# Hybrid decoder step on one core: 32 weight blocks as three products of rounded parts and rests

## The chip, the cores and the metric

The kernel runs on one core of a Trainium2 chip. Its engines are TensorE (PE, the matrix multiplier), VectorE (DVE), ScalarE (ACT), GpSimd (POOL) and SyncE (SP, which here only issues DMAs). The metric is the device time of one execution in microseconds. Three runs of the kernel before gave 1707.65, 1708.34 and 1708.51 us, with a median of 1708.34 us.

## The reference, cut to what matters

One layer of a decoder, for 512 prompt tokens and 8 sequences of 4 sample tokens, 544 columns in all:

```
cq, ckv, kr, z, xbc, dt, mq, g = split(x @ w_in)          # g holds three gates
o_mla = latent attention: queries from cq, keys and values from ckv, kr
        (8 heads; the sample tokens read a paged cache of 2048 tokens each)
o_ssm = Mamba-2 state space branch from z, xbc, dt
o_mem = 4-head cross attention of mq into 256 memory tokens
m  = sig(gA)*(o_mla@WoA) + sig(gB)*(o_ssm@WoB) + sig(gM)*(o_mem@WoM)
x1 = LN(alpha*x + m @ w_out)
y  = LN(alpha*x1 + relu(x1@w_up+b_up)^2 @ w_down + b_down)
```

All inputs and outputs are float32. The outputs are y, the new cache rows (ckv, krope), the keys and values of the memory tokens (mem_k, mem_v), and the new states of the state space branch.

## The kernel before

Activations lie transposed: features on the 128 partitions, 544 tokens in the columns, a tensor of 1024 features as 8 chunks of 128 x 544. Weights come as a stream of blocks of 128 x 1024 (512 KB) through a ring of four slots; SP loads block n into its slot once block n - 3 has begun on PE. One block, used on 8 chunks, gives 128 output features: `project` (from L1727) issues 16 matmuls, two halves of 272 columns times 8 chunks, into one PSUM accumulator. In float32 every matmul stands as two records in the trace. Two accumulators, acc0 and acc1, alternate.

The stages follow one another: `dt`, `conv`, `ssm`, `mem_k`, `heads`, `sample`, `values` with `merge_a`, `merge_m`, `out`, and the feed-forward part `up`/`down`. From `merge_m` on the kernel already works with three products: `products` (from L1774) multiplies rounded weight by rounded input, rounded weight by the input's rest, and the weight's rest by the rounded input, all of type float32r, each standing as one record. ACT makes the rounded part (a Copy to float32r, L706) and POOL the rest (a subtraction, L523).

Around the change:

- `mem_k`: eight blocks on the 256 memory tokens. ACT copies the result into `mk` and sends it to the output; the stage overlaps the end of the latents on ACT and DVE.
- `heads` (PE from L2083): for each of 8 heads the scores (L2093, L2094), the next head's queries (L2045), one gate block of x (`project`, L1736), the turned probabilities (L2105), the first half of W_o_ssm on the branch output (`half_of_16(0)`, L2078), the values (L2112), the next head's keys and values (L2063, L2069), and the second half (`half_of_16(1)`). ACT does the exponentials, copies and the gate's tanh; DVE the maxima, the scaling and the gated product into MG.
- `sample` (PE from L2123): for each of 8 sequences the scores against 16 cached pages (L2129, L2133), one block of mq (`project`, L1736), the turned probabilities (L2146), one gate block whose two halves have the cached values between them (L2165), and one block of memory values (L2181). POOL loads the pages of the next sequence, 16 DMAs of 160 KB (L501); for each of four slots it waits until PE has used it (`keys_used`). PE waits for all four slots before it begins the scores. SP and ACT load the cached rows, 8 DMAs of 128 KB each (ACT at L946).
- Then SP loads the cached memory keys, four DMAs of 1 MB (L635), and behind them the first blocks of W_o_mla for `merge_a`, which PE uses at L1736 on `attended`, after the memory scores (L2195) and the values (L2236).

Each engine takes its instructions in the order written; waits are on semaphores. The transfers of one issuing engine's queue are served in the order of issue.

Of the kernel before, what the change touches and what calls it, by code (L numbers as in the profile page):

```python
# [3 lines left out]
P = 128  # L4
# [29 lines left out]
RING = 4  # L34
# [104 lines left out]
SPLIT_FROM = blocks_before("out") - MERGE_SPLIT  # L139

# [32 lines left out]
def program(nc, stream, x_t, mem_t, const, vec, conv_state, ssm_state, pages, ckv_rows, page_cols,  # L173
# [7 lines left out]
    with ExitStack() as ctx:  # L181
# [3 lines left out]
        ring = sb("ring", RING * BLOCK)  # L185
        cst = sb("cst", CW)
        vecs = sb("vecs", VW)
        xt = sb("xt", KC * T)
# [17 lines left out]
        with ExitStack() as rounded_work:  # L206
            rounded_work.enter_context(nc.sbuf_tensor("under_rounded", [P, (D_INNER // P + KC) * T + ROUNDED_AT], F))
            rounded = rounded_work.enter_context(nc.sbuf_tensor("rounded", [P, ROUNDED], R))

# [152 lines left out]
        mk = work[:, xdt_at:xdt_at + 8 * N_MEM].rearrange("p (c m) -> p c m", m=N_MEM)  # L362
# [38 lines left out]
        k.at = keys_at  # L401
        mem_slots = [k(2048) for _ in range(2)] + slot_b
# [42 lines left out]
        def _(pool):  # L445
# [81 lines left out]
            t.skip("rounded", 2 * KC)  # L527
# [21 lines left out]
        def _(sp):  # L549
# [3 lines left out]
            def load(n=1):  # L553
                for _ in range(n):
                    at = block_at.value()
                    s = at % RING
                    if at >= SPLIT_FROM + RING:
                        sp.wait_ge(sem["split_ready"], at - RING - SPLIT_FROM + 1)
# [59 lines left out]

            sp.wait_ge(sem["state_and_ids_loaded"], 2 * 16)
# [17 lines left out]
            load(2)  # L637
            for n in range(4):
                cached_mem(n)
            load(3)  # L640
# [17 lines left out]
        def _(act):  # L658
# [29 lines left out]
            def gain_bias(gain, bias, parts, rounded):  # L688
                for c, of in parts:
# [6 lines left out]
                    t.skip("biased")  # L696

# [74 lines left out]
            for g in range(GROUPS):  # L772
# [98 lines left out]
                t.skip("y_ready", 2)  # L871
            act.preload_act_table_set(LN_EXP)
# [6 lines left out]
            for i in range(KC):  # L879
                p = (i + 1) % 2  # L880
                act.wait_ge(sem[f"acc{p}_ready"], t.next(f"acc{p}_ready"))
                act.activation(mk[:, i, :], acc[p][:, 0, 0:N_MEM], ACT.Copy).then_inc(sem[f"acc{p}_free"], 1)
                t.skip(f"acc{p}_free")
                if i == 1:
# [6 lines left out]
            act.dma_start(o["mem_k"], mk).then_inc(sem["stored"], 16)  # L891
# [5 lines left out]
            act.activation(ckv_new, bank[3][0:NS, 0:KV_LORA], ACT.Copy).then_inc(sem["new_read"], 1)  # L897

# [21 lines left out]
            read_kv()  # L920
            for h in range(MLA_HEADS):
# [4 lines left out]
                if h < MLA_HEADS - 1:  # L926
                    read_q()
                read_gate(1, h)
# [7 lines left out]
                if h < MLA_HEADS - 1:  # L936
                    read_kv()

# [10 lines left out]
            cached_rows(0)  # L949
            act.wait_ge(sem["stored"], t.next("stored", 48))  # L950
            for b in range(DEC_BATCH):
# [12 lines left out]
                act.activation(s_w, s_diff, ACT.Exp, scale=A_SCALE).then_inc(sem["s_w_ready"], 1)  # L964
                act.wait_ge(sem["acc1_ready"], t.next("acc1_ready"))
# [29 lines left out]
            act.wait_ge(sem["mem_used"], 2 * DEC_BATCH)  # L995
            for c in range(KC):
# [12 lines left out]
            for c in range(KC):  # L1009
                act.wait_ge(sem["low_even"], t.next("low_even", KC + 1 if c == 0 else 1))  # L1010
# [36 lines left out]
        def _(dve):  # L1047
# [417 lines left out]
            variance(k_rstd, lambda half: acc[0][:, half, :], "ckv_summed", KV_LORA, "var_ready")  # L1465
            t.skip("var_ready", 2)
# [16 lines left out]
            dve.wait_ge(sem["stage_over"], t.next("stage_over"))  # L1483
            for j in range(2):
# [31 lines left out]
            read_q_lat(0)  # L1516
            for h in range(MLA_HEADS):
# [10 lines left out]
                for qb in range(NB):  # L1528
                    weights(prob[qb], stats[qb], "exp_ready", "prob_ready")
                if h < MLA_HEADS - 1:  # L1530
                    read_q_lat(h + 1)
                else:
# [3 lines left out]
                    queries(0)  # L1536
                t.skip("acc0_ready"), t.skip("acc0_free")
                dve.wait_ge(sem["acc0_free"], t.value("acc0_free"))
# [891 lines left out]
```

## Time and profile before

| | before |
|---|---|
| median of three runs | 1708.34 us |
| the profiled execution, its own time | 1711.24 us |
| span of the profiled execution | 1709.5 us |
| PE busy | 1666.8 us, 98% |
| PE share of the chain that ended last | 89% |
| DVE busy | 734.0 us, 43% |
| ACT busy | 412.8 us, 24% |
| POOL busy | 406.6 us, 24% |
| mean granted TensorE clock | 0.989 |
| DMA | 206.23 MB, mean 121 GB/s |

All times of the trace are counted from the start of the span. PE's matmul records overlap, since matmuls are pipelined: what a group costs is read from the start of its first to the start of what follows, not from the mean of one record. The heads lie at about 488 to 804 us, the sample turns at 804 to 1015 us, `merge_m` begins at 1130 us.

### The profile page before, as it was taken

What the parts mean: (1) busy time and instruction counts of PE and PEld (TensorE: products, weight loads), DVE (VectorE), ACT (ScalarE), POOL (GpSimd) and SP (SyncE); (2) the same over time, 40 slices, a digit from 0 to 9 for tenths busy, and PEclk for the clock granted to TensorE, in tenths of its full rate; (3) what the DMA queues carried; (4) which work ended last, traced back from release to release, by engine and by line L of the source; (5) the groups of instructions that cost most, each with busy time, mean ns of one, the idle gap of its engine ahead of it and who ended that gap; (6) DMA issues with size and microseconds to landing.
All of it is one profiled execution on the core that took longest, in us unless ns stands there. A gap on an engine that the chain in (4) does not pass through costs nothing.

```text
span 1709.5 us, 25873 instructions
## 1 busy us (share of the span) xinstructions
PE 1666.8 (98%) x10438; PEld 1411.1 (83%) x10438; DVE 734.0 (43%) x1302; ACT 412.8 (24%) x809; POOL 406.6 (24%) x344
## 2 busy tenths in 40 slices
PE   8999999999999999999999999999997999999995
PEld 6877787787877777787777777779997999999995
DVE  5567686774311111112122122343478761177334
ACT  2252434425221211111111110142225111111122
POOL 0041231314010000000333300014445333344432
PEclk9999999999999999999999999999998999999998
DMA  5425233252362121223777764432321322222211
GB/s 192 150 81 174 68 124 123 95 179 81 123 208 68 62 74 62 62 76 117 229 253 238 233 248 170 163 123 87 98 88 40 92 91 88 87 87 87 87 62 53
DMA packets 70409, 206.23 MB, mean 121 GB/s; under 512 B 10161, under 2 KB 26802, under 8 KB 65682
## 3 DMA queue, kind: packets, MB, share of 16 engines
q1 hardware_dynamic: 50384, 151.67, 27.0%
q10 hardware_dynamic: 13762, 31.93, 5.3%
q0 software_dynamic: 6144, 20.98, 4.0%
q8 instruction: 82, 1.34, 0.3%
q14 instruction: 37, 0.30, 0.1%
HBM read 189.68 MB, written 14.86 MB: 120 GB/s over the span
## 4 chain that ended last, share of the span: by engine, by line
PE 89%; DVE 6%; issue 2%; ACT 1%; DMA 1%; POOLq 0%; POOL 0%; SPq 0%; DVEq 0%; ACTq 0%
PE acc L1736 30%; PE acc L1776 29%; PE acc L2078 7%; PE acc L2045 3%; PE acc L2028 2%; PE acc L2181 1%; PE bank L2093 1%; PE bank L2112 1%; PE bank L2094 1%; PE bank L2133 1%; DVE work L1230 1%; PE bank L2195 1%; PE bank L2063 1%; PE bank L2069 1%; PE bank L2266 1%
## 5 line engine op out<-in xcount | busy, mean ns | idle before, releaser
L1736 PE MATMUL acc<-xt,ring 128*128 128x272 f32 x2272 | 543.2, 395 | 0.0
L1736 PEld LDWEIGHTS acc<-xt,ring 128*128 128x128 f32 x2272 | 425.7, 190 | 101.1 <-issue 17.6
L1776 PE MATMUL acc<-x_parts,f_parts 128*128 128x272 f32 x1408 | 221.0, 293 | 9.3 <-DVE x_parts L1157 6.1
L523 POOL TENSOR_TENSOR f_parts<-ring,f_parts 128x1024 fp32r<-128x1024 f32 x65 | 157.8, 2428 | 247.9 <-ACT f_parts L706 247.7
L1776 PEld LDWEIGHTS acc<-x_parts,f_parts 128*128 128x128 f32 x1408 | 197.5, 192 | 11.8 <-issue 6.0
L501 POOL DMA_DIRECT2D work<-in_page_cols x128 | 68.8, 538 | 464.8 <-PE bank L2133 367.7
L1776 PE MATMUL acc<-f_parts 128*128 128x272 f32 x1344 | 172.3, 289 | 0.0
L1776 PEld LDWEIGHTS acc<-f_parts 128*128 128x128 f32 x1344 | 170.4, 188 | 0.1
L706 ACT ACTIVATE f_parts<-ring 128x1024 fp32r<-128x1024 f32 x65 | 69.0, 1061 | 238.9 <-PE acc L1776 204.5
L2078 PE MATMUL acc<-branch,ring 128*128 128x272 f32 x512 | 120.0, 392 | 0.0
L2078 PEld LDWEIGHTS acc<-branch,ring 128*128 128x128 f32 x512 | 96.0, 190 | 18.8
L1699 DVE TENSOR_SCALAR f_parts<-attended 128x544 fp32r<-128x544 f32 x32 | 76.3, 2383 | 1.1
L1230 DVE SCALAR_TENSOR_TENSOR work<-work,vecs 128x600 f32<-128x600 f32 x72 | 68.5, 951 | 2.4
L1776 PE MATMUL acc<-f_parts,mg_parts 128*128 128x272 f32 x528 | 68.8, 289 | 0.0
L523 POOL TENSOR_TENSOR mg_parts<-ring,mg_parts 128x1024 fp32r<-128x1024 f32 x21 | 50.8, 2417 | 71.1 <-ACT mg_parts L706 71.1
L1776 PEld LDWEIGHTS acc<-f_parts,mg_parts 128*128 128x128 f32 x528 | 67.3, 188 | 0.2
L1736 PE MATMUL acc<-attended,ring 128*128 128x272 f32 x256 | 62.8, 405 | 0.5 <-DVE attended L1608 0.5
L1776 PE MATMUL acc<-x_parts,mg_parts 128*128 128x272 f32 x480 | 62.1, 289 | 0.6 <-DVE attended L1693 0.6
L1776 PEld LDWEIGHTS acc<-x_parts,mg_parts 128*128 128x128 f32 x480 | 61.0, 188 | 0.8 <-DVE attended L1693 0.8
L1736 PEld LDWEIGHTS acc<-attended,ring 128*128 128x128 f32 x256 | 49.9, 196 | 12.2 <-issue 1.2
L1683 DVE TENSOR_TENSOR xt<-xt,acc 128x544 f32<-128x544 f32 x11 | 7.9, 722 | 111.8 <-PE acc L1776 111.8
L471 POOL TENSOR_TENSOR work<-work 128x384 f32<-128x384 f32 x32 | 34.8, 1087 | 73.9 <-ACT work L800 73.9
(349 smaller groups left out, 2029.8 us busy)
## 6 DMA issues: line engine op xcount, KB each, us to landing
ring<-in_stream SPq DMA_DIRECT2D x216, 512.0 KB, 3.6
work<-in_page_cols POOLq DMA_DIRECT2D x128, 160.0 KB, 3.2
attended<-in_ssm_state ACTq DMA_DIRECT2D x8, 1024.0 KB, 6.2
work<-cum_rows SPq DMA_DIRECT2D x32, 256.0 KB, 4.5
out_ssm_s<-attended ACTq DMA_DIRECT2D x8, 1024.0 KB, 5.6
work<-in_ckv_rows ACTq DMA_DIRECT2D x64, 128.0 KB, 3.4
work<-in_ckv_rows SPq DMA_DIRECT2D x64, 128.0 KB, 3.0
work<-in_memk_cols SPq DMA_DIRECT2D x8, 1024.0 KB, 6.8
```

Of the source, the lines that this page charges most:

```text
L471: pool.tensor_tensor(r, r, C_[:, P:SEQ], MUL).then_inc(sem["c_scaled"], 1)
L501: pool.dma_start(keys[kq][:, i * KEYS_W:(i + 1) * KEYS_W], page_cols[p]).then_inc(sem[f"keys_in_slot{kq}"], 16)
L523: pool.tensor_tensor(lo, ring[:, s * BLOCK:(s + 1) * BLOCK], hi.bitcast(F), SUB).then_inc(sem["split_ready"], 1)
L706: act.activation(hi, ring[:, s * BLOCK:(s + 1) * BLOCK], ACT.Copy).then_inc(sem["hi_ready"], 1)
L1230: dve.scalar_tensor_tensor(out=c, in0=ext[j][:, i:i + CL], scalar=tap(i), in1=c, op0=MUL, op1=ADD).then_inc(sem[signal], 1)
L1699: dve.tensor_scalar(hi, q, 1.0, None, MUL).then_inc(sem["dve_step"], 1)
L1736: m = pe.matmul(acc[p][:, half, 0:width], w[:, k * P:(k + 1) * P], x(kk)[:, half * width:(half + 1) * width], start=kk == 0, stop=kk == n_ ...
L1776: m = pe.matmul(acc_half, w[:, k * P:(k + 1) * P], x[:, kk, of], start=kk == 0 and n == 0, stop=kk == last and n == 2)
L2028: m = pe.matmul(acc[p][:, 0, 0:N_MEM], w[:, k * P:(k + 1) * P], mem[:, k, :], start=k == 0, stop=k == KC - 1)
L2045: m = pe.matmul(acc[p][:, half, 0:HT], w[:, c * 256 + off:c * 256 + off + P], cq[:, c, half * HT:(half + 1) * HT], start=c == 0, stop=c == 2)
L2063: m = pe.matmul(bank[0][:, :], w[:, c * P:(c + 1) * P], ckv[:, c, 0:SEQ], start=c == 0, stop=c == 1)
L2078: m = pe.matmul(acc[1][:, half, 0:HT], w[:, k * P:(k + 1) * P], BR[:, kk, half * HT:(half + 1) * HT], start=kk == 0, stop=kk == 2 * KC - 1)
```

## The change

Thirty-two weight blocks are split in the heads and the sample turns: the gate block and the first half of W_o_ssm of each head, and the mq and gate blocks of each sequence. ACT rounds the block into one of two buffers (`W_HIGH`), DVE subtracts and puts the rest into the ring slot itself (`ring_low` lies over `ring`), and PE issues three products of 16 instead of 16 float32 matmuls. x and the first 8 chunks of the branch output are split once: the rests of x overwrite x (`x_low` lies over `xt`), so x is loaded again before `merge_m`. The rounded parts take the place of the memory tokens and of `mk`; the memory tokens are loaded again for the sample turns, and `mk` is read back from the output it was stored to. The scratch for dynamic DMAs is set to 4096 bytes.

```
+SPLIT_AT = [blocks_before("heads") + at for h in range(MLA_HEADS) for at in (
+    (5 * h + 3, 5 * h + 4) if h < MLA_HEADS - 1 else (5 * h + 2, 5 * h + 3))]
+SPLIT_AT += [blocks_before("sample") + 3 * b + i for b in range(DEC_BATCH) for i in range(2)]
...
+        ring_low = sb("ring_low", RING * BLOCK, R)
...
+        x_low = sb("x_low", KC * T, R)
+        high = sb("high", 2 * BLOCK + T, R)
...
-            t.skip("rounded", 2 * KC)
+            t.skip("rounded", 4 * KC), t.skip("hi_ready", HEAD_SPLIT), t.skip("split_ready", HEAD_SPLIT)
...
 # SP, behind the loads up to the second block of the sample turns
+            def begun_behind(at):
+                sp.wait_ge(sem["blocks_begun"], CREDIT["blocks_begun"] + at + 2)
+            begun_behind(SPLIT_AT[2 * MLA_HEADS - 1])
+            sp.dma_start(mem, mem_t).then_inc(sem["mem_loaded"], 16)
...
-                if n < 2:
+                if n == 0:
                     sp.wait_ge(sem["keys_used"], CREDIT["keys_used"] + 4 * DEC_BATCH)
+                elif n == 1:
+                    begun_behind(SPLIT_AT[HEAD_SPLIT - 1])
...
             load(2)
+            sp.wait_ge(sem["keys_used"], CREDIT["keys_used"] + 4 * DEC_BATCH)
+            sp.wait_ge(sem["stored"], 4 * 16)
+            sp.dma_start(mk, o["mem_k"]).then_inc(sem["mem_loaded"], 16)
             for n in range(4):
                 cached_mem(n)
+            sp.dma_start(X, x_t).then_inc(sem["x0_loaded"], 16)
             load(3)
...
 # ACT
+            def round_head_block(i):
+                at = SPLIT_AT[i]
+                s = at % RING
+                if i >= 2:
+                    act.wait_ge(sem["blocks_begun"], CREDIT["blocks_begun"] + SPLIT_AT[i - 2] + 2)
+                act.wait_ge(sem[f"weights_in_slot{s}"], 16 * loaded_before(at + 1, s))
+                act.activation(W_HIGH[i % 2], ring[:, s * BLOCK:(s + 1) * BLOCK], ACT.Copy).then_inc(sem["hi_ready"], 1)
...
+            round_chunks(XH, X, range(LATE_X))          # behind the last group's squares
...
+                if i == 4:
+                    act.wait_ge(sem["latents_ready"], 1)
+                    round_chunks(XH, X, range(LATE_X, KC))
+                if i in (5, 6):
+                    round_chunks(BH, BR, range(2 * i - 10, 2 * i - 8))
...
             act.activation(ckv_new, bank[3][0:NS, 0:KV_LORA], ACT.Copy).then_inc(sem["new_read"], 1)
+            round_chunks(BH, BR, range(4, KC))
...
             read_kv()
+            round_head_block(0)
             for h in range(MLA_HEADS):
...
                     read_q()
+                round_head_block(2 * h + 1)
                 read_gate(1, h)
...
                     read_kv()
+                round_head_block(2 * h + 2)
...
             cached_rows(0)
+            round_head_block(2 * MLA_HEADS + 1)
...
                 act.activation(s_w, s_diff, ACT.Exp, scale=A_SCALE).then_inc(sem["s_w_ready"], 1)
+                if b < DEC_BATCH - 1:
+                    round_head_block(2 * MLA_HEADS + 2 * b + 2)
...
                     cached_rows(b + 1)
+                    round_head_block(2 * MLA_HEADS + 2 * b + 3)
...
 # DVE
+            def rest_of_head_block(i):
+                s = SPLIT_AT[i] % RING
+                of = slice(s * BLOCK, (s + 1) * BLOCK)
+                dve.wait_ge(sem["hi_ready"], t.next("hi_ready"))
+                dve.tensor_tensor(ring_low[:, of], ring[:, of], W_HIGH[i % 2].bitcast(F), SUB).then_inc(sem["split_ready"], 1)
+            rest_of_chunks(XL, X, XH, range(LATE_X))
...
             read_q_lat(0)
+            rest_of_chunks(BL, BR, BH, range(4, KC))
+            rest_of_head_block(0)
...
                     weights(prob[qb], stats[qb], "exp_ready", "prob_ready")
+                rest_of_head_block(2 * h + 1)
...
+                rest_of_head_block(2 * h + 2)      # behind read_q_lat, before the gated product
...
+            rest_of_head_block(2 * MLA_HEADS + 1)
             for j in range(KC):
...
                 dve.wait_ge(sem["s_coef_ready"], t.next("s_coef_ready"))
+                if j < KC - 1:
+                    rest_of_head_block(2 * MLA_HEADS + 2 * j + 2)
...
                 dve.wait_ge(sem["mem_v_read"], t.next("mem_v_read"))
+                if j < KC - 1:
+                    rest_of_head_block(2 * MLA_HEADS + 2 * j + 3)
...
 # PE
+            def three_products(out, w_high, w_low, high_parts, low_parts, last, half, first_chunk=None):
+                of = halves[half]
+                for k in range(KC):
+                    if first_chunk and half == 0:
+                        pe.wait_ge(sem[first_chunk], t.next(first_chunk))
+                    for n, (w, x) in enumerate(((w_high, high_parts), (w_high, low_parts), (w_low, high_parts))):
+                        m = pe.matmul(out[:, half, 0:HT], w[:, k * P:(k + 1) * P], x[k][:, of],
+                                      start=k == 0 and n == 0, stop=last and k == KC - 1 and n == 2)
...
+            def project_split(p, first_chunk=None, between=None):
+                pe.wait_ge(sem[f"acc{p}_free"], t.next(f"acc{p}_free"))
+                w_high, w_low = next_split_block()
+                three_products(acc[p], w_high, w_low, XH, XL, True, 0, first_chunk)
+                if between:
+                    between()
+                m = three_products(acc[p], w_high, w_low, XH, XL, True, 1)
+                m.then_inc(sem[f"acc{p}_ready"], 1)
...
-                project(0, of_x)                    # heads
+                project_split(0, None if h else "low_even")
...
-                half_of_16(0)
+                first_of_16(h)
...
-                half_of_16(1)
+                second_of_16()
...
-                project(0, of_x)                    # sample turns
+                project_split(0)
...
-                project(1, of_x, between=cached_values)
+                project_split(1, between=cached_values)
...
+            pe.wait_ge(sem["mem_loaded"], 3 * 16)       # before the memory scores
...
-    nc = bacc.Bacc("TRN2", target_bir_lowering=False, num_devices=1)
+    nc = bacc.Bacc("TRN2", target_bir_lowering=False, num_devices=1, dynamic_dma_scratch_size=4096)
```

## Rows read from the trace of the kernel before

**Rows 1.** The page, busy time, share of the span and instructions.

```profile
PE 1666.8 (98%) x10438; PEld 1411.1 (83%) x10438; DVE 734.0 (43%) x1302; ACT 412.8 (24%) x809; POOL 406.6 (24%) x344
```

**Rows 2.** Waits of PE: who waited for whom, us in total, times, longest.

```profile
PE bank L2129 <- DMA work<-in_page_cols: 1.8, 1, 1.8
```

**Rows 3.** Timeline, one head: start, us, engine, line, operands, count.

```profile
570.86 7.50 PE L2078 MATMUL acc<-branch,ring 128*128 128x272 f32 x32
...
578.20 0.39 PE L2093 MATMUL bank<-work 128*128 128x128 f32 x2
...
588.38 7.58 PE L1736 MATMUL acc<-xt,ring 128*128 128x272 f32 x32
...
595.79 1.25 PE L2105 MATMUL bank<-cst,work 128*128 128x128 f32 x10
```

**Rows 4.** Timeline, feed-forward stage, three blocks of three products each.

```profile
1337.15 6.20 PE L1776 MATMUL acc<-x_parts,mg_parts 128*128 128x272 f32 x48
...
1355.27 6.20 PE L1776 MATMUL acc<-x_parts,mg_parts 128*128 128x272 f32 x48
```

**Rows 5.** Groups by line, shapes apart: busy us, mean ns, idle before.

```profile
L706 ACT ACTIVATE f_parts<-ring 128x1024 fp32r<-128x1024 f32 x65 | 69.0, 1061 | 238.9 <-PE acc L1776 204.5 <-issue 34.2
...
L1653 DVE TENSOR_TENSOR m_low<-branch,m_low 128x544 fp32r<-128x544 f32 x8 | 5.2, 720 | 0.7 <-ACT m_low L1005 0.7
```

**Rows 6.** Timeline of PE, fifth sample turn, scores to scores.

```profile
907.95 1.08 PE L2129 MATMUL bank<-work 128*32 128x256 f32 x16
...
910.85 7.60 PE L1736 MATMUL acc<-xt,ring 128*128 128x272 f32 x32
918.29 0.60 PE L2146 MATMUL bank<-cst,work 128*128 128x128 f32 x4
...
933.91 0.42 PE L2129 MATMUL bank<-work 128*32 128x256 f32 x4
```

**Rows 7.** Timeline of POOL, same turn, first and last of 16 page loads.

```profile
911.39 0.54 POOL L501 DMA_DIRECT2D work<-in_page_cols  x1 [7.85 <-PE bank L2133]
...
928.67 0.54 POOL L501 DMA_DIRECT2D work<-in_page_cols  x1 [0.61 <-issue]
```

**Rows 8.** Line 501, window 928.6:928.7, the last of these loads alone.

```profile
DMA to landing us min/median/max: 3.6/3.6/3.6
```

**Rows 9.** Timeline, seventh to eighth sample turn: a POOL load, then PE's scores.

```profile
967.00 0.55 POOL L501 DMA_DIRECT2D work<-in_page_cols  x1 [3.15 <-issue]
...
987.70 1.08 PE L2129 MATMUL bank<-work 128*32 128x256 f32 x16 [1.80 <-DMA work<-in_page_cols]
...
988.57 3.51 PE L2133 MATMUL bank<-work 128*32 128x512 f32 x16
```

**Rows 10.** Windows: busy us (x) of PE, PEld, DVE, ACT, POOL; PEclk, DMA, GB/s.

```profile
988.80:992.10 3.30, 3.30 (x22) 1.04 (x14) 0.00 (x0) 0.00 (x0) 0.00 (x0) 0.50 0.85 280
```

**Rows 11.** Timeline, ACT and DVE at the start of the fifth sample turn.

```profile
904.80 7.98 ACTq L946 DMA_DIRECT2D work<-in_ckv_rows  x8
...
911.04 0.18 DVE L1546 TENSOR_TENSOR work<-bank,cst 32x32 f32<-32x32 f32 x1 [1.99 <-PE bank L2139]
...
912.37 0.15 DVE L1556 TENSOR_SCALAR work<-work 128x1 f32<-128x1 f32 x1
...
912.83 0.69 ACT L953 ACTIVATE work<-bank,work 128x512 f32<-128x512 f32 x1 [7.99 <-DVE work L1556]
```

**Rows 12.** Timeline, end of the sample turns, the first merge_a block.

```profile
1011.68 10.79 SPq L563 DMA_DIRECT2D ring<-in_stream  x3
...
1016.43 0.35 ACTq L975 DMA_DIRECT2D out_mem_v<-work  x1
...
1024.79 10.03 PE L1736 MATMUL acc<-attended,ring 128*128 128x272 f32 x32 [0.52 <-DVE attended L1608]
```

**Rows 13.** Windows, columns as above: the 1 MB memory keys being loaded.

```profile
1006.00:1010.00 4.00, 4.00 (x33) 2.61 (x26) 0.48 (x1) 0.00 (x0) 0.00 (x0) 1.00 1.01 426
```

**Rows 14.** Line 635, window 1060:1064, one 1 MB load on an idle queue.

```profile
DMA to landing us min/median/max: 4.7/4.7/4.7
```

More of the change, by code:

```diff
@@ L400, in program @@
         assert k.at <= after_heads
-        k.at = keys_at
-        mem_slots = [k(2048) for _ in range(2)] + slot_b
+        mem_slots = [work[:, at:at + 2048] for at in (keys_at + 8 * N_MEM, xdt_at)] + slot_b
         slot_k = [a.rearrange("p (c m) -> p c m", m=N_MEM) for a in mem_slots]
@@ L696, in gain_bias, with round_chunks @@
                     t.skip("biased")
+            def round_head_block(i):
[5 more added lines that the diff above has]
+                act.activation(W_HIGH[i % 2], ring[:, s * BLOCK:(s + 1) * BLOCK], ACT.Copy).then_inc(sem["hi_ready"], 1)
+                t.skip("hi_ready")
+            def round_chunks(high_parts, whole, cs):
+                for c in cs:
+                    act.activation(high_parts[c], whole[:, c, :], ACT.Copy).then_inc(sem["rounded"], 1)
             def split_block(i):
@@ L1465, in _, with rest_of_chunks @@
             variance(k_rstd, lambda half: acc[0][:, half, :], "ckv_summed", KV_LORA, "var_ready")
+            def rest_of_chunks(low, whole, high_parts, cs):
+                for c in cs:
+                    dve.wait_ge(sem["rounded"], t.next("rounded"))
+                    dve.tensor_tensor(low[c], whole[:, c, :], high_parts[c].bitcast(F), SUB).then_inc(sem["low_even"], 1)
+            def rest_of_head_block(i):
[4 more added lines that the diff above has]
+            rest_of_chunks(XL, X, XH, range(LATE_X))
             t.skip("var_ready", 2)
@@ L1483, in _ @@
             dve.wait_ge(sem["stage_over"], t.next("stage_over"))
+            rest_of_chunks(XL, X, XH, range(LATE_X, KC))
+            rest_of_chunks(BL, BR, BH, range(4))
             for j in range(2):
@@ L1740, in project, with next_split_block @@
                                 m.then_inc(sem["blocks_begun"], 1)
+                m.then_inc(sem[f"acc{p}_ready"], 1)
[7 more added lines that the diff above has]
+                                      start=k == 0 and n == 0, stop=last and k == KC - 1 and n == 2)
+                        if half == 0 and k == 0 and n == 0:
+                            m.then_inc(sem["blocks_begun"], 1)
+                return m
+            def next_split_block():
+                s, i = (used.next() - 1) % RING, t.value("split_ready")
+                t.skip(f"weights_in_slot{s}", 16)
+                pe.wait_ge(sem["split_ready"], t.next("split_ready"))
+                return W_HIGH[i % 2], ring_low[:, s * BLOCK:(s + 1) * BLOCK]
+            def project_split(p, first_chunk=None, between=None):
[5 more added lines that the diff above has]
+                m = three_products(acc[p], w_high, w_low, XH, XL, True, 1)
                 m.then_inc(sem[f"acc{p}_ready"], 1)
@@ L2071, in keys_values, with first_of_16, second_of_16 @@
                 m.then_inc(sem["v_ready"], 1)
-            def half_of_16(b):
+            def first_of_16(h):
+                w_high, w_low = next_split_block()
+                for half in range(2):
+                    three_products(acc[1], w_high, w_low, BH, BL, False, half, None if h else "low_even")
+            def second_of_16():
                 w = next_block()
@@ L2276, in _ @@
                     cached_mem_values((5, 6, 7))
+            pe.wait_ge(sem["x0_loaded"], 32 + 16)
             project(0, of_x)
```

44 lines of the change are left out of this document (32 added, 12 removed).

## The prediction

> **What bounds the kernel now.** I read the page first: PE is busy for 98% of the span [rows 1], so a change counts where it shortens or stops PE. The list of PE's waits is next: in the whole sample stage there is one wait worth the name, 1.8 us for the cached pages before the eighth turn [rows 2]. Then the timelines, stage by stage, since the change touches two stages with different neighbours. In a head, PE goes from one block into the next without a gap [rows 3]. In a sample turn it does so too, 25.96 us from scores to scores (933.91 - 907.95) [rows 6], but beside it POOL issues the pages of the next turn, 16 loads one after another, for nearly the whole turn [rows 7]. The reader should see there how little room is left once PE gets shorter. Six of the seven intervals between scores are like this one; the seventh is 27.83 us, since POOL stood still for 3.15 us before one load [rows 9].
>
> **What a block gains.** A float32 block takes 578.20 - 570.86 = 7.34 us (half of W_o_ssm) and 595.79 - 588.38 = 7.41 us (gate) [rows 3], the mq block 918.29 - 910.85 = 7.44 us [rows 6]. A block as three products takes (1355.27 - 1337.15) / 3 = 6.04 us where nothing stops PE [rows 4]; 48 instead of 16 matmuls are in it, and their weight loads. So 1.30, 1.37 and 1.40 us are saved.
>
> **Heads.** 8 x (1.37 + 1.30) = 21.4 us. Each head adds two roundings on ACT of 1.06 us and two subtractions on DVE; the 544-column one takes 0.72 us [rows 5], and for 1024 columns I estimate 1.2 us. The rest of the first W_o_ssm half is queued on DVE behind the scaling of the probabilities, which PE also waits for, and done about 1.2 us later; PE has the end of the gate block and ten transposes before it needs it. The rest of the next gate block is made during the keys, values and second W_o_ssm half, over 10 us. Both are hidden by PE's other blocks; uncovered, each would cost up to 1.2 us a head, 19 us in all. At the first head ACT rounds four chunks (an estimate by width from [rows 5]: 0.6 us each) ahead of the copy of the queries, under PE's own query matmuls: between 0 and 2.4 us, and I take 0.3, because most of that cover is left. The roundings and rests in front of the heads stand beside the eight mem_k blocks on engines that mostly wait for PE there: 0.
>
> **Sample turns.** PE alone would save 2 x 1.40 = 2.8 us and reach the next scores after 23.16 us. The pages don't follow. From the scores at 907.95 the first load is issued at 911.39, when PE has used a slot, the last at 928.67, and it lands 3.6 us later, at 932.27 [rows 6 to 8]: 24.3 us, of which the change shortens nothing, as PE frees the first slot in the same unchanged scores. These rows stand for six undisturbed intervals; in the other five the difference is 23.8 to 24.3. With 0.1 us to wake up, an interval becomes about 24.35 us, and PE waits some 1.2 us in each. So each of six intervals gains 1.6 us, not 2.8: 9.7 us. Bounds: 0 (if the loads take longer at the higher rate) and 16.8 (if they land over a microsecond sooner). The seventh interval is set by POOL already, pause included: 0. The last turn loads no pages: 2.8 us.
>
> A second loop is nearly as long. ACT issues eight row loads for 7.98 us and only then makes the exponentials, at 912.83; DVE made the maxima from 911.04 to 912.52 [rows 11]. Now a rounding (1.06) follows the row loads on ACT, and DVE waits for it and subtracts (1.2) before it gets to the maxima. In old times: 912.83 + 1.06 + 1.2 + 1.5 for the maxima + 1.1 for the exponentials = 917.7. PE needs them when the mq block ends, at 910.85 + 6.04 = 916.9, or 918.1 with the 1.2 us that it waits for pages. So the wait for pages covers it; without it, this chain would take 0.8 us a turn.
>
> A wait has a second price. After the 1.80 us wait at the eighth turn [rows 9] the granted clock was 0.50, the 1.2 GHz level, from 988.8 to 992.1 [rows 10], and the scores took at least 988.57 + 3.51 - 987.70 = 4.4 us where the ordinary turn needs 2.9 to the mq block [rows 6]: some 1.6 us lost, with the few small matmuls behind. The added waits are shorter, so I charge this for one of six turns: 1.6 us. Bounds: none and all six.
>
> **Behind the sample turns.** SP used to issue four 1 MB loads of memory keys before the last memory-value block began, and the first W_o_mla block at 1011.68, when it had begun [rows 12]. Now mk and one key load go early, and three key loads wait for that same moment, followed by x (128 x 4352 floats, 2.23 MB), and then the W_o_mla block. That is 3.15 + 2.23 + 0.52 = 5.90 MB in order in one queue. At the 426 GB/s reached there [rows 13] it takes 13.9 us, plus the 2.2 us by which a single 1 MB load exceeds that rate (4.7 - 2.5) [rows 14]: it lands at 1027.8 in old times. PE asks for it at 1024.79 [rows 12], with work between that the change leaves alone. So PE stalls for 3.0 us; the 1 MB store of mem_v that ACT issues at 1016.43 shares the engines and could add 2.5. I take 4.0, between 0 and 6.5; it was covered before because 2.2 MB less stood in the way. The reload of the memory tokens is issued when the last head's second W_o_ssm half begins, ahead of SP's first row loads, and has that half, the scores and two blocks of the first turn in front of its use: 0; without that cover the 4.7 us of such a load.
>
> **Sum.** Profiled execution 1711.24 (span 1709.5 and 1.74 around it) - 21.4 + 0.3 - 9.7 - 2.8 + 1.6 + 4.0 = 1683.2 us. The median of the runs shown is 2.9 us below the profiled one: 1680.3, so 1680 us.
>
> **Rivals.**
>
> A, pages don't bind: all 32 blocks show, 8 x (2.67 + 2.8) = 43.8 us, and with 0.3 and 4.0 lost the time is 1668.8 us; 1664.8 without the last stall. For it: PE waited once only. Against it: in the six undisturbed intervals the loads land only 1.6 to 2.1 us before the scores, and PE would gain 2.8. Chance 0.09.
>
> B, the clock falls at every turn. The wait of 1.2 us returns in each, and after the one wait that the trace has, the clock was at the low level; then the scores take 1.6 us longer, the slots are freed later, and the interval is 24.35 + 1.6 = 26.0, no gain in six intervals: 1680.3 + 9.7 - 1.6 = 1688.4 us. Against it: it needs 1.2 us to do what 1.8 did. Chance 0.20. The Trainium skill speaks for it, "TensorE: Matmul & The Clock Gate", section "HAM oscillation — how this bites in real kernels": a loop in which each pass waits for a DMA starts each pass at the low clock. The trace agrees for the one wait that it has; no other turn waits.
>
> C, slower: POOL's ring of page loads. The change cuts the scratch for dynamic DMAs to 4096 bytes. A load lands about 3.6 us after issue and the next is issued 1.15 us after it [rows 7, 8], so three or four must be in flight; from the point where only two fit, a load takes about (3.6 + 0.5) / 2 = 2.1 us instead of 1.15, an interval 24.3 + 15 x 0.95 = 38.6 us, and seven of them cost 14.2 x 7 = 99 us over the forecast: about 1780 us. Against it: no row shows POOL held back by a ring, and none shows what the old scratch held. Chance 0.04. The Trainium skill, "SBUF — State Buffer", section "SBUF size: 192, 224, or 256?", says that this scratch is where the software DMA's descriptors stand; with the 16-byte descriptors and the nine per engine of "DMA: Bandwidth & Descriptors", section "The descriptor swizzle", my estimate is 256 / 9 = 28 loads, and C would not happen. No run here shows it.
>
> D, the change doesn't do what it says: in these stages, with other operands and more DMA beside them, the products take no less than float32. Then only 0.3 + 4.0 is left, 1712.6 us, slower by 0.25%. Against it: rows 4 are the same shape on the same engine. Chance 0.03.
>
> **How the numbers follow.** My forecast has 0.60, with its own range from 1672 to 1689; 0.04 is left for waits on ACT or DVE in the heads that I have not seen. A reaches down to 1665, B up to 1689, and an uncovered subtraction in half the heads' blocks to about 1694. The range from 1665 to 1694 leaves out C, D and part of the last 0.04. A measurement of this kernel tells apart about 0.2%, 3.4 us. Faster: 0.60 + 0.09 + 0.20 + half of the unseen = 0.91; the same 0.03 (unseen, and some of D); slower 0.06 (C, most of D).
>
> **What would show it.** Right: 36.6 us from head to head; six intervals of 24.2 to 24.6 us between scores, each with a PE wait of about 1.2 us on the pages; POOL's loads still 1.15 us apart; a wait of 3 to 6 us before the first merge_a block on the ring's DMA; full clock in most turns. Intervals near 23.2 show A, intervals near 26 with clock 0.50 in the scores B, loads 2 us apart C, blocks over 7 us D. The forecast fails most simply if the heads are not 2.7 us shorter each, because DVE or ACT hands over a block late.

## The result and the profile after

The changed kernel takes 1700.57 us (median of 6 runs, 1696.59 to 1701.75) beside 1708.51 us for the kernel before on the same chip (6 runs): ratio 0.9946, 95% interval 0.9932 to 0.9959. It is faster by 0.5%, 7.9 us, where 28 us were forecast, and lies outside the range of 1665 to 1694 us. The profiled execution took 1697.17 us with a span of 1694.5.

The spans of the two traces, cut at PE's first scores of a head and of a sample turn (us), show where the forecast holds:

| stretch | before | forecast | after |
|---|---|---|---|
| start to the first head's scores | 499.6 | 499.9 | 500.3 |
| head to head | 39.25 | 36.6 | 36.72 |
| start to the first sample's scores | 804.1 | 783.0 | 784.6 |
| seven intervals between sample scores | 183.6 | 175.5 | 185.1 |
| eighth scores to the end | 721.8 | 723.0 | 724.9 |
| span | 1709.5 | 1681.5 | 1694.5 |

So 19.5 us came in ahead of the sample turns and nothing more after that: the sample turns as a whole became longer, though 14 of their blocks inside these intervals became shorter. The page of after, first the busy times (they answer to [rows 1]), then a group of section 5, the new subtractions on DVE:

```profile
PE 1630.6 (96%) x10950; PEld 1412.6 (83%) x10950; DVE 781.0 (46%) x1350; ACT 453.2 (27%) x857; POOL 406.8 (24%) x344
...
L1538 DVE TENSOR_TENSOR ring_low<-ring,high 128x1024 fp32r<-128x1024 f32 x32 | 39.2, 1224 | 86.5 <-ACT high L738 86.3
```

PE is busy for 36.2 us less, and the kernel is only 15 us shorter by the span. The rest is nearly all waiting. The list of its waits (who waited for whom, us in total, times, longest), against [rows 2]:

```profile
PE bank L2247 <- DMA work<-in_page_cols: 14.5, 7, 2.8
PE acc L1824 <- DMA ring<-in_stream: 7.8, 1, 7.8
```

The heads first. The timeline of PE, scores, gate block, transposes and the next head's scores (start, us, engine, line, operands), against [rows 3]:

```profile
573.84 0.38 PE L2211 MATMUL bank<-work 128*128 128x128 f32 x2
...
584.02 0.37 PE L1837 MATMUL acc<-work_high,high 128*128 128x272 f32 x1
...
590.19 0.60 PE L2223 MATMUL bank<-cst,work 128*128 128x128 f32 x4
...
610.56 0.38 PE L2211 MATMUL bank<-work 128*128 128x128 f32 x2
```

A head takes 36.72 us, and the block of three products 590.19 - 584.02 = 6.17 us. The list of waits has no wait of PE for a rounding or a rest in the heads.

Now two sample turns, PE (answers to [rows 6, 9]). The first begins after a wait of 1.75 us, the second after one of 2.79:

```profile
862.02 1.08 PE L2247 MATMUL bank<-work 128*32 128x256 f32 x16 [1.75 <-DMA work<-in_page_cols]
862.89 1.93 PE L2251 MATMUL bank<-work 128*32 128x512 f32 x16
...
864.89 0.39 PE L1837 MATMUL acc<-work_high,high 128*128 128x272 f32 x1
...
871.06 0.60 PE L2264 MATMUL bank<-cst,work 128*128 128x128 f32 x4
...
888.30 1.94 PE L2247 MATMUL bank<-work 128*32 128x256 f32 x16 [2.79 <-DMA work<-in_page_cols]
889.98 2.43 PE L2251 MATMUL bank<-work 128*32 128x512 f32 x16
...
892.50 0.39 PE L1837 MATMUL acc<-work_high,high 128*128 128x272 f32 x1
```

And POOL in the same turns: the first load of each, and in the first turn also the two loads around its longest step and the last one (answers to [rows 7]):

```profile
865.43 0.54 POOL L524 DMA_DIRECT2D work<-in_page_cols  x1 [6.79 <-PE bank L2251]
...
878.10 0.54 POOL L524 DMA_DIRECT2D work<-in_page_cols  x1 [0.61 <-issue]
879.75 0.54 POOL L524 DMA_DIRECT2D work<-in_page_cols  x1 [1.11 <-issue]
...
883.49 0.54 POOL L524 DMA_DIRECT2D work<-in_page_cols  x1 [0.61 <-issue]
...
893.04 0.54 POOL L524 DMA_DIRECT2D work<-in_page_cols  x1 [9.01 <-PE bank L2251]
```

The load of 883.49 alone, from issue to landing (answers to [rows 8]):

```profile
DMA to landing us min/median/max: 4.7/4.7/4.7
```

The windows after the waits (busy us of PE, PEld, DVE, ACT, POOL; then the granted clock, the DMA share and GB/s), against [rows 10]. The first four follow waits of 2.19, 2.79, 1.87 and 2.28 us, the last two the waits of 1.42 and 1.75; 942.2 to 945.6, after 2.17 us, is at 0.50 too:

```profile
836.40:839.80 3.40, 3.40 (x23) 1.30 (x16) 1.10 (x1) 1.06 (x1) 0.00 (x0) 0.50 0.82 265
887.60:891.00 3.40, 2.70 (x24) 1.32 (x28) 0.00 (x0) 0.97 (x1) 0.00 (x0) 0.50 0.96 337
914.90:918.30 3.40, 3.33 (x24) 1.34 (x28) 0.00 (x0) 0.11 (x1) 0.00 (x0) 0.50 0.88 251
969.50:972.90 3.40, 3.25 (x24) 1.34 (x28) 0.00 (x0) 0.69 (x1) 0.00 (x0) 0.50 0.84 262
...
809.50:812.90 3.40, 3.38 (x42) 1.94 (x43) 0.00 (x0) 0.00 (x0) 0.00 (x0) 1.00 0.85 237
862.00:865.40 3.40, 3.38 (x42) 1.94 (x43) 0.00 (x0) 0.31 (x1) 0.00 (x0) 1.00 0.90 284
```

This is the loop that the forecast missed, in one reading. After five of the seven waits the clock is at 0.50, the 1.2 GHz level. The scores then take 892.50 - 888.30 = 4.20 us instead of 864.89 - 862.02 = 2.87. POOL's first load waits for the slot that these scores free (L2251), so it starts 893.04 - 888.30 = 4.74 us after them instead of 865.43 - 862.02 = 3.41. PE finishes late by as much as the pages do, finds the same wait again at the next scores, and the clock falls again. The intervals are 24.94, 25.68, 26.82, 26.28, 26.66, 27.30 and 27.38 us.

Last, the first merge_a block (answers to [rows 12]): SP's queue with the last three memory keys, x and the next three weight blocks, ACT's store of mem_v, and PE. Then the landings, by the view of the line: x, and the first of the three weight blocks, which PE waits for:

```profile
991.06 1.29 SPq L665 DMA_DIRECT2D work<-in_memk_cols  x3
992.39 0.74 SPq L673 DMA_DIRECT2D xt<-in_x_t  x1
993.17 8.68 SPq L586 DMA_DIRECT2D ring<-in_stream  x3
```

```profile
995.81 0.36 ACTq L1036 DMA_DIRECT2D out_mem_v<-work  x1
```

```profile
1010.90 9.04 PE L1824 MATMUL acc<-attended,ring 128*128 128x272 f32 x32 [7.84 <-DMA ring<-in_stream]
```

```profile
DMA to landing us min/median/max: 17.1/17.1/17.1
```

```profile
DMA to landing us min/median/max: 17.6/17.6/17.6
```

### The profile page after: what moved, and what is told of

Read it like the earlier page. It is cut to its first block, busy times and chain, and to the rows that moved or that the text cites. A ratio compares the mean times of both kernels' runs of the same rounds, so it can differ in the third digit from the quotient of the medians.

```text
span 1694.5 us, 27030 instructions
## 1 busy us (share of the span) xinstructions
PE 1630.6 (96%) x10950; PEld 1412.6 (83%) x10950; DVE 781.0 (46%) x1350; ACT 453.2 (27%) x857; POOL 406.8 (24%) x344
## 4 chain that ended last, share of the span: by engine, by line
PE 80%; DVE 6%; issue 5%; DMA 4%; POOLq 2%; ACT 1%; POOL 1%; SPq 0%; DVEq 0%; ACTq 0%
PE acc L1891 29%; PE acc L1824 21%; PE acc L1837 7%; PE acc L2197 3%; PE acc L2160 3%; POOLq L519 2%; DMA work<-in_page_cols 2%; PE acc L2143 2%; POOL work L524 1%; PE bank L2251 1%; DMA ring<-in_stream 1%; PE bank L2211 1%; PE bank L2230 1%; PE bank L2212 1%; DVE work L1292 1%
## 5 line engine op out<-in xcount | busy, mean ns | idle before, releaser
L1824 PE MATMUL acc<-xt,ring 128*128 128x272 f32 x1504 | 358.9, 395 | 0.0
L1824 PEld LDWEIGHTS acc<-xt,ring 128*128 128x128 f32 x1504 | 282.4, 190 | 67.7 <-issue 12.0
L1837 PE MATMUL acc<-work_high,high 128*128 128x272 f32 x464 | 138.5, 299 | 0.0
L1837 PE MATMUL acc<-work_high,ring_low 128*128 128x272 f32 x464 | 133.9, 289 | 0.0
L1837 PE MATMUL acc<-x_low,high 128*128 128x272 f32 x384 | 110.8, 289 | 0.0
L1837 PEld LDWEIGHTS acc<-work_high,high 128*128 128x128 f32 x464 | 87.4, 188 | 5.7 <-issue 5.3
L1837 PEld LDWEIGHTS acc<-work_high,ring_low 128*128 128x128 f32 x464 | 87.7, 189 | 0.0
L1538 DVE TENSOR_TENSOR ring_low<-ring,high 128x1024 fp32r<-128x1024 f32 x32 | 39.2, 1224 | 86.5 <-ACT high L738 86.3
L1837 PEld LDWEIGHTS acc<-x_low,high 128*128 128x128 f32 x384 | 72.9, 190 | 0.2 <-issue 0.2
```

The costliest lines, as they stand in the source:

```text
L1538: dve.tensor_tensor(ring_low[:, of], ring[:, of], W_HIGH[i % 2].bitcast(F), SUB).then_inc(sem["split_ready"], 1)
L1824: m = pe.matmul(acc[p][:, half, 0:width], w[:, k * P:(k + 1) * P], x(kk)[:, half * width:(half + 1) * width], start=kk == 0, stop=kk == n_ ...
L1837: m = pe.matmul(out[:, half, 0:HT], w[:, k * P:(k + 1) * P], x[k][:, of], start=k == 0 and n == 0, stop=last and k == KC - 1 and n == 2)
```

## The experiments

Ratios are to the kernel before on the same chip, with a 95% interval. The kernel before takes 1708.51 us beside the changed kernel, 1708.36 beside four of the experiments (small ring, heads alone, fillers, SP's page loads) and 1708.30 beside the other four, so times are also compared with each other directly.

**The small ring by itself (rival C).** The kernel before with the change's smaller scratch and nothing else:

```diff
-nc = bacc.Bacc("TRN2", target_bir_lowering=False, num_devices=1)
+nc = bacc.Bacc("TRN2", target_bir_lowering=False, num_devices=1, dynamic_dma_scratch_size=4096)
```

> The kernel before with the scratch for dynamic DMAs set to 4096 bytes, and nothing else. Theory (the sample turns lost their gain to the clock and to pages that land later, the ring has no part): the time of the kernel before within 0.2% (1705 to 1712 us), page loads 1.15 us apart, the last one of a turn landing after 3.0 to 3.6 us, intervals of 25.96 us. Rival (the smaller ring makes the loads slower): steps of 1.65 us within a turn or last landings of 4 us and more, and PE waits on the pages in more than one turn.

Measured: 1707.25 us (10 runs) beside 1708.36, ratio 0.9988 (0.9978 to 0.9997). POOL in one turn, and the landings of all its loads in the sample stage:

```profile
896.59 0.54 POOL L501 DMA_DIRECT2D work<-in_page_cols  x1 [0.61 <-issue]
897.74 0.54 POOL L501 DMA_DIRECT2D work<-in_page_cols  x1 [0.61 <-issue]
899.38 0.54 POOL L501 DMA_DIRECT2D work<-in_page_cols  x1 [1.11 <-issue]
```

```profile
DMA to landing us min/median/max: 2.4/3.3/5.7
```

In the kernel before the landings are 2.4/3.2/5.3 us. Rival C is refuted: the loads stay 1.15 us apart and PE never waits for pages. But the expectation that all of them do is missed by one step: in every turn one step is 899.38 - 897.74 = 1.64 us. It comes with the smaller scratch, as this kernel has no other edit, and it is in the changed kernel too (878.10 to 879.75 there). It costs POOL half a microsecond a turn, which the kernel before has room for. In the changed kernel, where PE waits for the pages, it lengthens the turn; that kernel was not run with the old scratch, so this price is read from the steps only. In exchange the pause of 3.15 us in one turn [rows 9] and PE's 1.8 us wait [rows 2] are gone here, and all seven intervals are 25.96 us, which agrees with the 1.1 us gained. Why the pause went was not tested.

**The heads alone.** The 16 sample blocks are float32 again, and x is loaded again before the sample turns instead of behind them. Core of the edit against the changed kernel:

```diff
-SPLIT_AT += [blocks_before("sample") + 3 * b + i for b in range(DEC_BATCH) for i in range(2)]
...
+            sp.dma_start(X, x_t).then_inc(sem["x0_loaded"], 16)   # ahead of cached_rows(0)
...
-            sp.dma_start(X, x_t).then_inc(sem["x0_loaded"], 16)   # behind the memory keys
...
-                project_split(0)
+                project(0, of_x)
...
-                project_split(1, between=cached_values)
+                project(1, of_x, between=cached_values)
```

> The change in the heads alone: the 16 blocks of the sample turns are float32 again, and x is loaded again before the sample turns instead of behind them. Theory (the heads gain what was forecast, the sample turns and what follows them lose): heads 36.7 us apart, sample intervals 25.96 us again, no long wait before the first merge_a block; 1708.5 - 20 = 1688 us (1685 to 1692), faster than the whole change. Rival (the heads gain only at the cost of later stages): 1696 us or more.

Measured: 1686.46 us (4 runs), ratio 0.988 (0.986 to 0.990). Half of the change is worth 22 us, 14 us more than the whole. Two scores in succession:

```profile
836.80 1.08 PE L2237 MATMUL bank<-work 128*32 128x256 f32 x16
...
862.76 1.08 PE L2237 MATMUL bank<-work 128*32 128x256 f32 x16
```

They are 25.96 us apart, as before, six times of seven (26.64 once), and the list of PE's waits has neither the pages nor the weight ring. So the loss belongs to the sample half of the change, x included, and the heads give what was forecast. The smaller scratch is in this kernel too.

**The clock by itself (rival B).** Two products of the identity with the latents, into a bank whose content is not read, stand ahead of PE's wait for the pages from the second turn on. They add work to PE and take nothing off the pages:

```diff
+                for _ in range(2 if b else 0):
+                    pe.matmul(bank[2][:, :], C("ident"), ckv[:, 0, 0:SEQ], start=True, stop=True)
```

> The changed kernel with two more 512-column float32 matmuls (0.94 us each by the trace of before) in front of each wait for the pages from the second turn on; their product goes to a bank that nobody reads. Theory (the low clock after the wait makes the scores slower, slots are freed later, so it lengthens the loop itself): granted clock 1.0 in the scores of nearly all turns, the first page load 3.4 us after the scores' start in each, intervals of about 25.6 us against 26.4, some 5 us faster than the changed kernel although PE does 13 us more: 1695 us (1692 to 1698). Rival (pages set the interval whatever the clock does, since PE waits anyhow): intervals of 26.4 us, 1700 us or more.

Measured: 1692.67 us (4 runs), ratio 0.9905 (0.9888 to 0.9921): 7.9 us faster than the changed kernel, with some 13 us more work on PE. The turns' window, the waits, and in one turn PE's scores and POOL's first load:

```profile
784.00:962.00 178.00, 174.63 (x1527) 141.96 (x1526) 55.24 (x172) 36.55 (x70) 59.60 (x111) 1.00 0.79 248
```

```profile
PE bank L2249 <- DMA work<-in_page_cols: 4.1, 6, 1.3
```

```profile
888.38 1.08 PE L2249 MATMUL bank<-work 128*32 128x256 f32 x16 [0.23 <-DMA work<-in_page_cols]
...
891.80 0.54 POOL L524 DMA_DIRECT2D work<-in_page_cols  x1 [6.85 <-PE bank L2253]
```

The clock stays at 1.00, the first load starts 3.41 to 3.44 us after the scores in every turn, and the mean interval is 25.85 us: 0.25 above the 25.6 that the theory expected. So the clock is shown as one cause. By medians it is worth 7.9 us, by the seven intervals of the two profiled executions 4.1 (181.0 against 185.1). Something else keeps the pages late by a little.

**What makes the last pages land late.** In the run above, from the second sample on, each of the 16 row loads of a turn is cut to 8 of its 256 columns:

```diff
-                        sp.dma_start(rows[kq][:, g * KV_LORA:(g + 1) * KV_LORA],
-                                     ckv_rows[page]).then_inc(sem[f"rows_in_slot{kq}"], 16)
+                        n = 8 if b else KV_LORA
+                        sp.dma_start(rows[kq][:, g * KV_LORA:g * KV_LORA + n],
+                                     ckv_rows[page][:, 0:n]).then_inc(sem[f"rows_in_slot{kq}"], 16)
...   # and the same for ACT's eight
```

> The kernel with two filler products before each wait for pages (clock kept up), and from the second sample on each of the 16 row loads of a turn carries 8 of its columns only, in the same place of each queue; the rows of the first sample stand in for the rest, so the samples' results are not the reference's. Theory (the last page loads land late, after 3.6 to 5.2 us instead of 3.0 to 3.6, because the next sample's row loads now run beside them): the last landings fall to 2.5 to 3.6 us, the turns from 25.85 us on average to 25.0 to 25.3, and the time from 1692.7 to about 1688 us. Rival (the weight blocks or the page loads themselves make them late): landings of 3.6 to 5 us as before, turns of 25.8 us, 1692 us.

Measured: 1687.16 us (4 runs), ratio 0.9875 (0.986 to 0.989), 5.5 us below the filled kernel. The last load of the fifth turn, issued at 909.60 in the filled kernel and at 906.83 here, by the view of its line in each:

```profile
DMA to landing us min/median/max: 5.2/5.2/5.2
```

```profile
DMA to landing us min/median/max: 2.6/2.6/2.6
```

Over the seven turns the last landings are 3.6 to 5.2 us there and 2.6 to 3.6 here. No pages are waited for, and all turns are 25.2 us, PE's own work with the two fillers. So the row loads that run beside the last pages make them late. The change had moved them there: in the fourth turn of before the first row loads of SP and ACT are issued at 900.43 and 904.80, beside a last page load at 903.01; in the same turn of after at 878.55 and 882.28, beside 883.49. Against the last pages SP's start 2.4 us earlier, ACT's 3.0; in the first six turns these are 2.2 to 2.4 and 2.7 to 3.0.

**The pages made faster.** SP, on a queue of its own, issues the four loads of the last page slot from the second turn on, and POOL only twelve:

```diff
-                for kq in range(4):
+                for kq in range(4 if b == 0 else 3):
...
+            def last_keys(b):
+                sp.wait_ge(sem["keys_used"], b * 4 + 4)
+                for g in range(4):
...
+                    sp.dma_start(keys[3][:, g * KEYS_W:(g + 1) * KEYS_W],
+                                 page_cols[page]).then_inc(sem["cum_stored"], 16)
...
-                load(3 if b < DEC_BATCH - 1 else 1)
+                load(2 if b < DEC_BATCH - 1 else 1)
+                if b < DEC_BATCH - 1:
+                    last_keys(b + 1)
+                    load()
...   # and PE's wait for the fourth slot on SP's loads
```

> The changed kernel with the four page loads of the fourth slot issued by SP instead of POOL from the second turn on, so POOL issues 12. Theory (POOL's chain of 16 loads is the loop): the last page lands 20 us or less after the scores' start, no wait of PE on pages, no low clock in the scores; then the second loop (row loads, rounding, rest, maxima, exponentials) sets some 24.0 us: 1700.6 - 7 x 2.4 = 1684 us (1679 to 1689). Rival (the DMA engines are the limit, whoever issues): intervals of 25.5 us or more with PE still waiting for pages, 1695 us or more.

Measured: 1680.43 us (4 runs), ratio 0.9833 (0.9817 to 0.985): 20 us faster than the changed kernel. SP needs 3.65 us for the four loads, no pages are waited for, the clock is at 1.00 in the turns, and the turns are 23.44 to 24.38 us. One wait is new, and the second shows its chain in one turn, ACT, DVE and PE in order of time:

```profile
PE bank L2279 <- ACT work L1026: 3.7, 7, 0.7
```

```profile
861.61 1.06 ACT L751 ACTIVATE high<-ring 128x1024 fp32r<-128x1024 f32 x1 [8.04 <-issue]
...
862.77 1.23 DVE L1551 TENSOR_TENSOR ring_low<-ring,high 128x1024 fp32r<-128x1024 f32 x1 [4.63 <-ACT high L751]
...
864.12 0.69 DVE L1646 TENSOR_REDUCE work<-bank 128x1 f32<-128x512 f32 x1
...
865.43 0.69 ACT L1024 ACTIVATE work<-bank,work 128x512 f32<-128x512 f32 x1 [2.76 <-DVE work L1653]
...
866.56 0.66 PE L2279 MATMUL bank<-cst,work 128*128 128x128 f32 x4 [0.64 <-ACT work L1026]
```

This is the second loop of the forecast: rounding behind the row loads, rest, maxima, exponentials, and PE waits for it 0.30 to 0.72 us a turn, 0.53 on average, once the pages no longer cover it.

**The second loop by itself.** The kernel of the last experiment, with ACT's rounding ahead of its row loads:

```diff
-                    cached_rows(b + 1)
                     round_head_block(2 * MLA_HEADS + 2 * b + 3)
+                    cached_rows(b + 1)
```

> SyncE takes the last page group's loads as in the run before of that kind, and ScalarE rounds the next turn's second weight block before it issues the next sample's row loads instead of after them. Theory (with the waits for pages gone, the order row loads, rounding, rest, maxima, exponentials sets the turn, and it costs the 0.6 to 0.7 us that TensorE waits at the transposes): those waits vanish, the turns shrink from 24.0 to 23.2 to 23.5 us, no pages are waited for, and the time is about 1675.5 us. Rival (the row loads, now later, become the late ones, or the rounding waits for its weight block): turns of 24 us or more, a wait at the values or at the transposes, and 1680 us or more.

Measured: 1675.22 us (4 runs), ratio 0.9807 (0.9792 to 0.9822), 5.2 us less. Two scores in succession:

```profile
831.88 1.08 PE L2262 MATMUL bank<-work 128*32 128x256 f32 x16
...
855.31 1.08 PE L2262 MATMUL bank<-work 128*32 128x256 f32 x16
```

The turns are 23.43 us, and the list of waits has none in them. The loop was the order on ACT, as the forecast had it.

**The stall behind the turns.** The changed kernel, with x loaded behind the next three weight blocks:

```diff
-            sp.dma_start(X, x_t).then_inc(sem["x0_loaded"], 16)
             load(3)
+            sp.dma_start(X, x_t).then_inc(sem["x0_loaded"], 16)
```

> The changed kernel, with the second load of x queued by SyncE behind the next three weight blocks instead of ahead of them. Theory (the 2.2 MB of x in front of the weight block hold up the first merge_a block, about 5.2 us at the 426 GB/s that the trace shows): the idle time before that block falls from 7.84 us to 2 to 3 us, the sample turns stay as in the changed kernel (mean interval 26.4), and the time is about 1695.5 us. Rival (the two 1 MB loads of memory keys and the late release of the slots hold the block up, x does not): the idle time stays at 7 to 8 us and the time at 1700.6 us. Second rival (the wait is passed on to a later weight block or to the second use of x): the idle time falls, and another of the same size appears in the next 60 us.

Measured: 1696.06 us (5 runs), ratio 0.9927 (0.9914 to 0.9941), 4.5 us less than the changed kernel. The wait for the block, and for the part on the hardware one wait for pages with the window behind it:

```profile
PE acc L1824 <- DMA ring<-in_stream: 2.6, 1, 2.6
```

```profile
973.66 1.08 PE L2247 MATMUL bank<-work 128*32 128x256 f32 x16 [1.90 <-DMA work<-in_page_cols]
```

```profile
973.60:977.00 3.40, 3.34 (x41) 1.92 (x42) 0.00 (x0) 0.41 (x1) 0.00 (x0) 1.00 0.88 278
```

The stall falls from 7.84 to 2.55 us and no other takes its place; x, 2.2 MB, was in front of the block. What is left, 2.55 us, was not taken apart; the three memory keys still stand ahead of the block. One part of the expectation is missed: the seven intervals are 27.04 us on average, not 26.4, though the edit changes nothing in them. The seven take 189.3 us here and 185.1 in the profiled execution of the changed kernel, whose six times are themselves 5.2 us apart; why the loop of pages varies so was not tested. The edit is better read behind the turns: from the eighth scores to the end 718.8 us against 724.9, 6.1 less.

**Three repairs together.** SP's page loads, the rounding first and the later x:

> The kernel with SyncE's page loads and the rounding first, and with the second load of x behind three weight blocks too. Theory: the two gains add, idle before the first merge_a block 2 to 3 us, turns of 23.2 to 23.5 us, about 1670.5 us. Rival (the faster turns make the weight blocks late by themselves): the idle time before merge_a stays over 6 us and the time is that of the kernel without the later load.

Measured: 1669.17 us (4 runs, 1668.16 to 1669.96), ratio 0.9772 (0.9757 to 0.9787), 31 us below the changed kernel and the fastest of all. Its waits:

```profile
PE acc L1837 <- DMA ring<-in_stream: 2.8, 1, 2.8
```

The turns stay at 23.43 us and the later x is worth 6.0 us here. The gains add.

## Why the prediction was wrong

**The heads: right.** 36.72 us from head to head against 36.6 forecast. The 0.3 us charged at the first head did not show: its scores come 0.7 us later, but PE is 0.65 us late already at its second group of matmuls (15.57 us from the start of the span against 14.92). The block is 6.17 us long where I took 6.04 from [rows 4], so a head gains 2.53 us, not 2.67. The rests on DVE take 1.22 us where 1.2 was estimated, and they are hidden.

**The sample turns: the step that failed.** It is "24.3 us, of which the change shortens nothing", and with it "I charge this for one of six turns". The loop of pages did bind, as I said. But its length was taken from a turn of before as if the change could only leave it alone, and it grew in three places. For the first six intervals, forecast 24.35 each, the excess is 11.6 us by the profiled execution. The first load started 1.3 to 1.6 us later in the three of these turns with the low clock, 4.3 us in all. The 16 issues took 17.8 to 18.1 us instead of the 17.28 of [rows 7], 4.2 us in all; half a microsecond a turn of this came with the smaller scratch, and the rest because [rows 7] is one of the quickest turns of before, where they take 17.3 to 17.6 without the pause. The last landings were 3.6 to 4.7 us instead of 3.6: 2.5 us. With 0.3 us more between the landing and PE's first matmul, that is 11.3 of 11.6.

The three hang together. I set the added waits at 1.2 us and argued that they were too short for the clock to fall; the first was 1.42 us and left the clock alone, but issue and landing had by then lengthened the loop, and the next wait was 2.19 us. From there rival B's mechanism ran, behind five of the six waits that followed the first. B is thus nearer in kind than my forecast, but its 1688.4 us is too low as well, since it had the clock alone. The Trainium skill, "TensorE: Matmul & The Clock Gate", section "HAM oscillation — how this bites in real kernels", describes a loop that starts each pass at the low clock after a DMA wait; the trace agrees in five of seven passes, and what this kernel adds is that the low clock itself made the next transfers late. By medians the clock is worth 7.9 us (filled against changed kernel) and the row loads beside the pages 5.5 us (thin rows against filled). The profiled execution of after is 3.4 us below its median, so these prices and the sums of the trace are not to be added.

**The stall behind the turns: right in kind, too small.** 7.84 us against 4.0, and outside the bounds of 0 to 6.5. I let the transfers run at 426 GB/s and add 2.2 us: 16.1 us for three memory keys, x and the block. By the trace the first of the three was issued at 991.06 and the block was there at about 1010.8, 19.7 us. The 1 MB store of mem_v, issued at 995.81, ran beside it, and I had taken 1.0 of its 2.5 us; from 997 to 1001 us the DMA engines moved 324 GB/s, in the stretches around it 414 to 424, which I estimate at another microsecond. PE also asked for the block 12.0 us after that issue (1003.06), not 13.1. Only 1.9 us of the excess show in the table, since PE's work on both sides of the stall took 1.6 us less than in before (values 3.66 against 4.24 us, the block 8.88 against 9.86).

**The rivals.** A's cause was wrong (the pages bind). With pages, order on ACT and x repaired the kernel takes 1669.2 us, where A had 1668.8 with the forecast's stall and 1664.8 without one. That this comes so near is in part luck: two blocks gain 2.53 us in a head and in a turn (25.96 to 23.43), not 2.67 and 2.8, and the pause in the seventh interval of before, which A left in, went as well. C is refuted by the small ring alone; the Trainium skill's figures of "DMA: Bandwidth & Descriptors", section "The descriptor swizzle", from which I had estimated room for 28 loads, are not contradicted; its nine descriptors per engine are for a transfer of 1 MiB, a load here has 160 KB, and nothing here shows the count. D is refuted by the 6.17 us of the blocks.

The second loop, left out of the sum since the pages covered it, was right in kind: 0.8 us a turn forecast, 0.30 to 0.72 us of waiting where the pages are out of the way.

By medians, the forecast of 1680 us misses 20.6 us. The two traces show 13.0 of it: 1.6 ahead of the turns, 9.6 in them, 1.9 behind. Most of the rest is that the profiled execution of before lies 2.9 us above its median and that of after 3.4 below. The repairs don't split this miss, they go beyond it: the pages give 20.1 us (which includes the clock and the shared landings), the order on ACT 5.2 more, x 6.0 more. And the upper end of the range, 1694, does not come out of its source: half of the heads' 16 blocks at 1.2 us each is 9.6, so about 1690.

## What to carry to other kernels

When a change makes the bounding engine shorter than a loop of transfers beside it, don't take that loop's length from the old trace: its start may hang on the engine that now waits (and may run at the lower clock after each wait), and other transfers move against it. Do the half that has no such loop first: the heads alone gave 22 us, the whole 8. A load that is not needed soon goes behind the weight blocks in its queue, not ahead of them.

## What the runs showed of the hardware

- In the changed kernel idle times of PE of 1.42 and 1.75 us were followed by the full clock, of 1.87 to 2.79 us by the low one; in the kernel before 1.80 us was followed by the low one [rows 9, 10], and in the run with the later x 1.90 us by the full one. The length of a single wait near 1.8 us did not decide.
- Two products of no use in front of a wait, 1.9 us a turn, made the changed kernel 7.9 us faster by medians, with the clock at 1.00 in all its turns.
- A scratch for dynamic DMAs of 4096 bytes did not slow the kernel before; one step of 16 became half a microsecond longer.
- Sixteen row loads of 128 KB a turn, issued beside the last page loads, moved the last pages' landing from 2.6-3.6 us (rows cut to 8 columns) to 3.6-5.2 us (full rows, filled kernel).
